# An encoder layer: sums of squares of q and k four product steps later, and exponentials ahead of the norm on ScalarE

### What does this kernel compute?

```python
proj = rmsnorm(x, norm1_g) @ w_in          # conv | q | k | v | memory q | gates
q = rmsnorm(q.reshape(B, S, 12, 64), q_g)  # the same for k with k_g
o, lse = dilated_window_attention(q, k, v, dilation, radius, slopes)   # 3 groups of heads
w = softmax(stack(lses), axis=0); o = sum(w * outs)
kv = rmsnorm(mem, mem_g) @ w_mem_kv        # keys normed, 4 heads of 128
xq = rmsnorm(xq, xq_g); p = softmax(xq @ k * E ** -0.5); y = p @ v
...
x = x + merged @ w_o
x = x + expert_choice_ffn(rmsnorm(x, norm2_g))   # 16 experts
```

### What was edited?

Two things move, and no instruction is added or taken away. On TensorE the matmul that sums the squares of segment t - 1 is issued behind six steps of product t instead of two; the rows' transposes and the units that stand amid the product are then ahead of it, behind two steps. On ScalarE the exponentials and copies of the units amid the product come ahead of the Ln and Exp of the norm.

```diff
@@ ScalarE
             for t, tk in enumerate(ticks):
                 s = tk["seg"]
+                for what, v in tk["amid"]:
+                    if what == "scores":
+                        exps(v)
+                    elif what == "values":
+                        o_copy(v)
                 if t >= 1 and t - 1 < NSEG and t - 1 in norm_no:
                     m = norm_no[t - 1]
                     sg = segs[t - 1]
...
                     act.wait_ge(lnexp, 2 * m + 1)
                     nc.scalar.activation(buf, buf, ACT.Exp, scale=-0.5).then_inc(lnexp, 1)
-                for what, v in tk["amid"]:
-                    if what == "scores":
-                        exps(v)
-                    elif what == "values":
-                        o_copy(v)
                 if s is not None and segs[s]["first"]:
                     split_hi(segs[s]["chunk"] + 1)
@@ TensorE
                 if tk["seg"] is not None:
                     product(tk["seg"], range(MID))
-                if t >= 1 and t - 1 in norm_no:
-                    square_sums(t - 1)
                 rows = ROW_TICKS.get(t, ())
                 if rows and t > 0:
                     rows_transposed(pe, rows[0], pair_bank, rows[0] if t else 0)
                 units_steps(tk["amid"])
                 two = len(tk["rounds"]) > 1 and tk["seg"] is not None
-                apart = two or len(rows) > 1 or t == 0
+                summed = t >= 1 and t - 1 in norm_no
+                apart = tk["seg"] is not None and (two or len(rows) > 1 or t == 0 or summed)
                 if apart:
                     product(tk["seg"], range(MID, LATE))
+                if summed:
+                    square_sums(t - 1)
```

### Where does the old version spend its time?

The page is one execution under the profiler, slowest core; times in us unless marked ns, Lnnn a source line. Parts: engine busy times, 40 slices in busy tenths (PEclk is TensorE's granted clock), DMA queues, the critical chain, the costliest instruction groups (busy, mean ns, idle before and its releaser), DMA issues. The chain is left out here.

```text
span 2432.4 us, 36685 instructions
## 1 busy us (share of the span) xinstructions
PE 2322.5 (95%) x14401; PEld 2042.5 (84%) x14401; DVE 1221.0 (50%) x1799; ACT 927.5 (38%) x1482; POOL 495.6 (20%) x310
## 2 busy tenths in 40 slices
PE   7999988998999999999999999799999999999997
PEld 5877765666888888888878788699999999999997
DVE  6444446545433230000154535876767766766763
ACT  6434433444600011211130223255555555555552
POOL 0011101110300000000000013224543444443442
PEclk9999999998999999999999999899999999999998
DMA  6300000001011112232246565588988887888882
GB/s 193 102 27 27 27 18 18 20 24 44 19 35 43 34 34 78 85 91 78 91 157 184 186 199 168 190 263 271 274 278 267 263 281 241 272 280 272 259 278 44
DMA packets 342673, 347.52 MB, mean 143 GB/s; under 512 B 13184, under 2 KB 323200, under 8 KB 342016
## 3 DMA queue, kind: packets, MB, share of 16 engines
q1 hardware_dynamic: 329248, 314.02, 40.6%
q0 software_dynamic: 12672, 31.46, 5.0%
q10 hardware_dynamic: 608, 0.00, 0.0%
HBM read 302.46 MB, written 42.99 MB: 142 GB/s over the span
## 5 line engine op out<-in xcount | busy, mean ns | idle before, releaser
L2533 PE MATMUL bank_pair<-tokens_hi_lo,ehi 128*128 128x320 f32 x2048 | 536.3, 348 | 5.0 <-issue 2.9
L2534 PE MATMUL bank_pair<-tokens_hi_lo,elo 128*128 128x160 f32 x2048 | 484.9, 237 | 0.0
L2534 PEld LDWEIGHTS bank_pair<-tokens_hi_lo,elo 128*128 128x128 f32 x2048 | 393.9, 192 | 0.0
L2533 PEld LDWEIGHTS bank_pair<-tokens_hi_lo,ehi 128*128 128x128 f32 x2048 | 387.2, 189 | 5.6 <-issue 5.6
L2283 ACT ACTIVATE ehi<-eraw 128x2048 fp32r<-128x2048 f32 x189 | 358.8, 1906 | 66.7 <-PE bank_pair L2534 66.5
L2354 DVE TENSOR_TENSOR elo<-eraw,ehi 128x2048 fp32r<-128x2048 f32 x142 | 332.8, 2345 | 19.7 <-ACT ehi L2283 19.7
L2256 POOL TENSOR_TENSOR elo<-eraw,ehi 128x2048 fp32r<-128x2048 f32 x47 | 237.1, 5045 | 379.0 <-ACT ehi L2283 379.0
L2533 PE MATMUL bank_pair<-hidden_hi_lo,ehi 128*128 128x320 f32 x1024 | 265.3, 346 | 0.0
L2534 PE MATMUL bank_pair<-hidden_hi_lo,elo 128*128 128x160 f32 x1024 | 241.3, 236 | 0.0
L1386 PE MATMUL bank_pair<-hT_hi,whi 128*128 128x512 f32 (+1 forms) x576 | 204.0, 354 | 1.2 <-PEq L1177 1.2
L1387 PE MATMUL bank_pair<-hT_lo,whi 128*128 128x512 f32 (+1 forms) x576 | 204.0, 354 | 0.0
(11 more groups left out here) (302 smaller groups left out, 4103.3 us busy)
## 6 DMA issues: line engine op xcount, KB each, us to landing
eraw<-in_w_eg SPq DMA_DIRECT2D x64, 1024.0 KB, 7.0
eraw<-in_w_eu SPq DMA_DIRECT2D x64, 1024.0 KB, 6.5
eraw<-in_w_ed SPq DMA_DIRECT2D x64, 1024.0 KB, 6.0
raw<-in_w_in SPq DMA_DIRECT2D x64, 512.0 KB, 4.2
scratch_g<-sig SPq DMA_DIRECT2D x24, 640.0 KB, 3.5
sig<-scratch_g SPq DMA_DIRECT2D x24, 512.0 KB, 3.6
wbr<-in_w_bc SPq DMA_DIRECT2D x16, 384.0 KB, 4.6
xt<-in_x SPq DMA_DIRECT2D x10, 512.0 KB, 4.4
```

What stands on the lines that cost most here:

```text
L2533: nc.tensor.matmul(out, wh, moving[:, k, :], start=(k == 0), stop=False)
L2534: ins = nc.tensor.matmul(out[:, HI], wl, moving[:, k, HI], start=False, stop=(k == KD - 1))
```

### What were the times without the change?

| | |
|---|---|
| time, median of 3 | 2431.76 us (2431.4 to 2434.7) |
| the profiled execution's own time | 2434.08 us |
| its span | 2432.4 us |
| TensorE (PE) busy | 2322.5 us, 95% |
| VectorE (DVE) busy | 1221.0 us, 50% |
| ScalarE (ACT) busy | 927.5 us, 38% |
| GpSimd (POOL) busy | 495.6 us, 20% |
| granted TensorE clock, mean | 0.979 |

### Faster or slower?

Slower: a run takes 2.2% more time than it did.

The changed kernel takes 2484.23 us (median; 2482.02 to 2490.61) against 2432.3 us: a ratio of 1.0215, 95% interval 1.0202 to 1.0227. It is 52 us slower, where 11 were forecast.

A forecast was written before the change was run, and what follows sets the result against it. TensorE, busy 95% of the span, was taken to set the pace where the change acts. 14 us lost in the memory ticks less 3 gained in the attention stretch gave 11 us slower: 2443 us, range 2434 to 2456.

The forecast's parts named there:

- The memory ticks: Four ticks after key segments: low weight half and normed rows come late, about 3.5 us a tick, 14 us lost.
- The attention stretch: Ticks with attention units: 9 us gained against 6 us lost, net 3 us gained.
- The gain: Attention stretch: most of TensorE's 8.6 us wait for squares goes, with perhaps 2 us of other waits: 9 us gained.
- a gain of 2 us: Attention stretch: perhaps 2 us of other TensorE waits, those behind exponentials, go.
- The loss: Attention stretch: the LS wait grows about 1.2 us in five new-chunk ticks, 6 us with some breaks between products.
- The strongest case against: Memory ticks lose only 3 us; removed waits keep the clock up in combining ticks: 2427 us; faster given 0.07.

### Why was the prediction wrong?

A tick is the product of one segment on TensorE with all that the other engines do beside it; ticks 1 to 4 follow the four key segments of the memory, the attention units lie in the ticks from 19 on, and in ticks 45 to 49 and 69 to 73 heads are combined. TensorE waits for four things here: the squares that it sums for the norm, the low half of the next chunk's weights, the normed rows of x that it transposes, and a small copy of a unit's log-sums (LS) that VectorE makes ahead of the unit's product with the values.

The direction was right, the size was not: 2443 us was forecast (2434 to 2456), and 2484.23 measured. The main cause of the 52 us is that the norm of a segment now leaves ScalarE and VectorE later, and what stands behind it in those two lists (the split of the next weights, the rows for the transposes and the copy to LS) reaches TensorE late. Moving only the split of the weights ahead of the norm (on ScalarE also ahead of the units' exponentials), with the sums as late as ever, brought the time from 2484.23 to 2460.4 us and the wait for LS from 19.6 back to 7.5 us. That shows the cause for 24 of the 52 us. Putting the sums of the memory ticks alone back gave 15.7 us, of which about 12 are not among these 24; for the remaining 16 or so the cause is read from the traces.

- **The memory ticks: right in mechanism and nearly in size.** The forecast was 3.5 us more for each of four ticks with a new chunk, 14 in all, because the low half of the weights and the rows come behind the norm. The period went from 7.2 to 10.9 us, and ticks 1 to 6 together lost 17.4 us, since the rows for ticks 5 and 6 were late too. With the sums of these ticks alone put back the kernel took 2468.49 us, 15.7 less.
- **The attention stretch: this step failed.** The forecast was a gain of 3 us, 9 gained against 6 lost. With the memory ticks put back, the rest of the change still cost 36 us. In the profiled executions ticks 8 to 72 lost 26.8 us, 22 of them waits. Four things in that step were wrong.
- **The gain was not there.** TensorE's wait for the squares, 8.6 us before, was to go almost whole. It is 8.7 us after. Nearly all of it stood in ticks in which heads are combined, and there ScalarE and VectorE set the pace: from the first exponential of the combining to the matmuls that spread its weights 19.9 us pass before and 20.1 after. A matmul placed later on TensorE only waits at another place. The forecast held that TensorE sets the pace wherever the change acts, from a busy share of 95% over the whole span.
- **ScalarE's reorder was booked as a gain of 2 us.** Alone, it makes the kernel 20.5 us slower (2453.19 us against 2432.69), while with the late sums alone, without the reorder, the kernel took 2521.47 us; the one half only mends a part of the other: the exponentials cannot start before the maxima are there, and the norm, whose sums are ready, waits behind them. In the tick that was read, the norm's Ln started 4 us after its sums. The forecast asked what would come earlier by the swap and never followed what would come later.
- **The loss was counted in too few ticks.** The wait for LS grew by 12.2 us (7.4 to 19.6) where 6 were forecast. In six ticks that begin a chunk it grew by 7.4, near the forecast; the other 4.8 lie in ticks that do not begin one. Other waits of which the forecast says nothing, for the maxima and for the combining weights above all, grew by some 9 us more.
- **The clock was not counted, and came out on the other side.** The strongest case against named the clock as a gain, with no row behind its size. In ticks 8 to 72 TensorE was busy for 480.35 us in place of 475.68 with the same matmuls, some 5 us by the lower clock. One tick without any wait took 10.13 us in place of 8.25 in this way. No run set the clock apart from the waits, so this share is read from the traces and not isolated.

So the 26.8 us lost in ticks 8 to 72 are about 22 of waits and 5 of clock. Between -0.2 and 1.9 us of the difference from before lie ahead of tick 1, varying from one kernel's profiled execution to the next; they are no part of the cause.

### What carries over to other kernels?

When one item of an in-order list is moved back, follow every item behind it, on each engine that it passes through, to the first one that the busiest engine waits for, in every kind of tick; here the item itself had slack, and the copies and splits behind it did not. A swap of two neighbours delays one of them: measure it alone, since half of a change can be a loss that only mends the other half. A busy share over the whole span does not say who sets the pace in one stretch. A short wait of the busiest engine is priced by its length only while the granted clock holds.

### What did the hardware show?

Waits of 2.2 to 2.3 us of TensorE, with small matmuls around them, were followed by 1.2 GHz in several ticks (tick 33 of the changed kernel: granted clock 0.73 over 10.13 us; tick 24 with ScalarE's reorder alone: 0.74 over 10.05 us). A wait of 2.01 us in the same place of another tick was not: the tick behind it took 8.73 us, as before. The length of the wait does not tell which it will be. The changed kernel and the one with the memory ticks put back issue the same instructions in the same order after tick 4, and both wait 2.4 us for LS in tick 41; tick 42 then took 7.61 us at a granted clock of 1.00 in the one and 10.20 us at 0.67 in the other. The share of the clock therefore differs from kernel to kernel for reasons that these runs do not show: in ticks 8 to 72 TensorE's busy time grew by 4.7 us with the whole change, and by 9.2 us with ScalarE's reorder alone.
